# A hybrid attention, convolution and expert layer on eight cores: transfers in 16 KB pieces through a ring of seven units

## What was changed

The ring becomes seven units of 16 KB for each partition. A unit takes two weight tiles, side by side in a row of 16 KB, in one transfer of 2 MB; the host lays the weights out for it. (A unit of the latent weights, `kvq`, has rows of 15 KB and holds four k-tiles; the query weights `uq`, of three tiles, take a unit of two and one of one.) A unit is free when both of its tiles are used. The expert tables become one table whose row is `u` and then `v`, so that one gather of 16 KB rows brings both tiles. The last two tiles are fetched apart: both `u`, then the next to last `v`, then the last `v` in two halves. The third tile of the input, 16 rows, has a buffer of its own.

```diff
-RING = 15
+UNITS = 7
+UNIT = 2 * D
...
-STREAM = ([("x", t) for t in X_ORDER]
-          + [item for i in range(KT // 2) for item in (("ch", 2 * i), ("ch", 2 * i + 1), ("kvq", i))]
-          + [("uq", k) for k in range(QT)] + [("b", k) for k in range(KT // 2)] + [("uk", k) for k in range(2)]
-          + [("uv", k) for k in range(2)] + [("wo", k) for k in range(KT)] + [("pq", k) for k in range(KT)])
+TILE_WIDTH = {"ch": D, "kvq": 2 * KV_W, "uq": HEADS * D_QK, "b": D, "uk": D, "uv": D, "wo": D, "pq": D}
+N_TILES = {"ch": KT, "kvq": KT // 2, "uq": QT, "b": KT // 2, "uk": 2, "uv": 2, "wo": KT, "pq": KT}
+STREAM = ([("x", 0)] + [item for i in range(KT // 2) for item in ([("ch", i)] + ([("kvq", i // 2)] if i % 2 == 0 else []))]
+          + [("uq", i) for i in range(2)] + [("b", i) for i in range(KT // 4)] + [("uk", 0), ("uv", 0)]
+          + [("wo", i) for i in range(KT // 2)] + [("pq", i) for i in range(KT // 2)])
 N_LOADS = len(STREAM)
-STREAM += [("u", g) for g in range(TILES)] + [("v", g) for g in range(TILES)]
+STREAM += [("peer", g) for g in range(TILES)]
...
-        ring = sb("ring", [P, RING, D])
+        ring = sb("ring", [P, UNITS, UNIT])
+        x_meta = sb("x_meta", [P, D])
...
-        def wait_slot_free(eng, n):
+        def wait_unit_free(eng, n):
-            if n >= RING:
-                kind, k = STREAM[n - RING]
+            if n >= UNITS:
+                kind, i = STREAM[n - UNITS]
                 if kind == "x":
                     eng.wait_ge(hT_odd, KT // 2)
+                elif kind == "peer":
+                    eng.wait_ge(used["v"], i + 1)
                 else:
-                    eng.wait_ge(used[kind], k + 1)
+                    eng.wait_ge(used[kind], min(2 * (i + 1), N_TILES[kind]))
...
+            for n in range(1, N_LOADS):
+                kind, i = STREAM[n]
+                wait_unit_free(sp, n)
+                w = TILE_WIDTH[kind]
+                lo, hi = 2 * i * w, min(2 * (i + 1), N_TILES[kind]) * w
+                src = weights[kind][:, lo:hi] if kind == "uq" else weights[kind][i]
+                sp.dma_start(ring[:, n % UNITS, 0:hi - lo], src).then_inc(landed[n % UNITS], 16)
...
+            for g in range(LATE[0]):
+                if g % TOPK == 0:
+                    pool.wait_ge(rows_ready, g // TOPK + 1)
+                n = PLACE["peer", g]
+                wait_unit_free(pool, n)
+                gather(ring[:, n % UNITS, :], peer_uv[:, :], rows[:, g:g + 1], gathered[n % UNITS])
+
+            half_rows = peer_uv.rearrange("e (h n) -> (e h) n", h=2)
+            quarter_rows = peer_uv.rearrange("e (h n) -> (e h) n", h=4)
+            for i, g in enumerate(LATE):
+                wait_unit_free(pool, PLACE["peer", g])
+                gather(slot("u", g), half_rows, late_rows[:, i:i + 1], late_u_landed[i])
+            gather(slot("v", LATE[0]), half_rows, late_rows[:, 2:3], next_to_last_v_landed)
+            for h in range(2):
+                gather(slot("v", LATE[1])[:, h * D // 2:(h + 1) * D // 2], quarter_rows, late_rows[:, 3 + h:4 + h],
+                       last_v_landed[h])
...
+    def units(tiles):
+        n, _, w = tiles.shape
+        return tiles.reshape(n // 2, 2, P, w).transpose(0, 2, 1, 3).reshape(n // 2, P, 2 * w)
...
-    shared.update(peer_u=np.ascontiguousarray(a["peer_u"][0]), peer_v=np.ascontiguousarray(halves_first))
+    shared.update(peer_uv=np.concatenate([a["peer_u"][0], halves_first], axis=1))
```

More of the change, by code:

```diff
@@ L127, with build @@
 X_ORDER = (2, 0, 1)
-STREAM = ([("x", t) for t in X_ORDER]
-          + [item for i in range(KT // 2) for item in (("ch", 2 * i), ("ch", 2 * i + 1), ("kvq", i))]
-          + [("uq", k) for k in range(QT)] + [("b", k) for k in range(KT // 2)] + [("uk", k) for k in range(2)]
-          + [("uv", k) for k in range(2)] + [("wo", k) for k in range(KT)] + [("pq", k) for k in range(KT)])
+TILE_WIDTH = {"ch": D, "kvq": 2 * KV_W, "uq": HEADS * D_QK, "b": D, "uk": D, "uv": D, "wo": D, "pq": D}
[3 more added lines that the diff above has]
+          + [("wo", i) for i in range(KT // 2)] + [("pq", i) for i in range(KT // 2)])
 N_LOADS = len(STREAM)
-STREAM += [("u", g) for g in range(TILES)] + [("v", g) for g in range(TILES)]
+STREAM += [("peer", g) for g in range(TILES)]
 PLACE = {item: n for n, item in enumerate(STREAM)}
-def build(nc, x_all, early_in, rows_in, middle_in, weights, peer_u, peer_v, out):
+LATE = (TILES - 2, TILES - 1)
+def build(nc, x_all, early_in, rows_in, middle_in, weights, peer_uv, out):
     ctx = ExitStack()
@@ L180, in build @@
         key = sb("key", [P, 2, TOPK])
-        row_f, rows, last_rows = sb("row_f", [P, TOPK]), sb("rows", [P, TILES], U32), sb("last_rows", [P, 2], U32)
+        row_f, rows, late_rows = sb("row_f", [P, TOPK]), sb("rows", [P, TILES], U32), sb("late_rows", [P, 5], U32)
         gate, gsum = sb("gate", [P, TOPK]), sb("gsum", [P, 4])
@@ L215, in build @@
         ident, same_token = EARLY.cut(early, "ident"), EARLY.cut(early, "same_token")
-        landed = [sem(f"landed{s}") for s in range(RING)]
-        gathered = [sem(f"gathered{s}") for s in range(RING)]
+        landed = [sem(f"landed{s}") for s in range(UNITS)]
+        gathered = [sem(f"gathered{s}") for s in range(UNITS)]
+        x_landed = [sem(f"x_landed{t}") for t in range(len(KEY_TILES))]
+        late_u_landed = [sem(f"late_u{g}_landed") for g in LATE]
+        next_to_last_v_landed, last_v_landed = sem("next_to_last_v_landed"), [sem(f"last_v{h}_landed") for h in range(2)]
         early_loaded, rows_loaded, middle_loaded = sem("early_loaded"), sem("rows_loaded"), sem("middle_loaded")
@@ L255, in build, with slot, wait_gathered @@
         gelu_done, mixing_ready = sem("gelu_done"), sem("mixing_ready")
-        first_half_landed, first_half_done = sem("first_half_landed"), sem("first_half_done")
+        first_half_done = sem("first_half_done")
         out_ready, stored = sem("out_ready"), sem("stored")
-        def slot(kind, k, width=D):
-            return ring[:, PLACE[kind, k] % RING, 0:width]
-        def wait_landed(eng, kind, k):
[L263 to L268, removed]
-        def wait_slot_free(eng, n):
-            if n >= RING:
-                kind, k = STREAM[n - RING]
+        def slot(kind, k):
+            if kind == "x":
+                return ring[:, PLACE["x", 0] % UNITS, k * D:(k + 1) * D] if k < 2 else x_meta[:, :]
+            if kind in ("u", "v"):
+                lo = 0 if kind == "u" else D
+                return ring[:, PLACE["peer", k] % UNITS, lo:lo + D]
+            w = TILE_WIDTH[kind]
+            return ring[:, PLACE[kind, k // 2] % UNITS, k % 2 * w:(k % 2 + 1) * w]
+        def wait_landed(eng, kind, k):
+            n = PLACE[kind, k // 2]
+            eng.wait_ge(landed[n % UNITS], 16 * len([m for m in range(1, n + 1) if m % UNITS == n % UNITS]))
+        def wait_gathered(eng, g):
+            n = PLACE["peer", g]
+            eng.wait_ge(gathered[n % UNITS], 16 * len([m for m in range(N_LOADS, n + 1) if m % UNITS == n % UNITS]))
+        def wait_unit_free(eng, n):
+            if n >= UNITS:
+                kind, i = STREAM[n - UNITS]
                 if kind == "x":
                     eng.wait_ge(hT_odd, KT // 2)
+                elif kind == "peer":
+                    eng.wait_ge(used["v"], i + 1)
                 else:
-                    eng.wait_ge(used[kind], k + 1)
+                    eng.wait_ge(used[kind], min(2 * (i + 1), N_TILES[kind]))
         spread_banks = (0, 1, 2, 4, 5, 6, 7, 0, 1)
@@ L288, in kvq_part @@
         def kvq_part(k, lo, n):
-            return slot("kvq", k // 2, 2 * KV_W).rearrange("p (k n) -> p k n", k=2)[:, k % 2, lo:lo + n]
+            return slot("kvq", k // 2).rearrange("p (k n) -> p k n", k=2)[:, k % 2, lo:lo + n]
         block = ctx.enter_context(nc.Block())
@@ L294, in _ @@
         def _(sp):
[L296 to L306, removed]
+            for t in X_ORDER:
+                lo, rows_n = KEY_TILES[t]
+                sp.dma_start(slot("x", t)[0:rows_n, :], x_all[lo:lo + rows_n, :]).then_inc(x_landed[t], 16)
+            sp.dma_start(middle[:, :], middle_in[:, :]).then_inc(middle_loaded, 16)
+            for n in range(1, N_LOADS):
+                kind, i = STREAM[n]
+                wait_unit_free(sp, n)
+                w = TILE_WIDTH[kind]
+                lo, hi = 2 * i * w, min(2 * (i + 1), N_TILES[kind]) * w
+                src = weights[kind][:, lo:hi] if kind == "uq" else weights[kind][i]
+                sp.dma_start(ring[:, n % UNITS, 0:hi - lo], src).then_inc(landed[n % UNITS], 16)
             sp.wait_ge(out_ready, 1)
@@ L317, in _, with gather @@
                                   ).then_inc(blocks_made, 1)
-            half_rows = peer_v.rearrange("e (h n) -> (e h) n", h=2)
-            for kind, g in STREAM[N_LOADS:]:
-                if kind == "u" and g % TOPK == 0:
+            def gather(o, table, index, done):
```

(43 more changed lines are left out.)

## What the kernel has to compute

```python
h = layer_norm(concat([meta, x]), ln0_g, ln0_b)
proj = h @ w_in                                  # 2048 x 4032
c_q, c_kv, k_rope, b_gate, c_gate, h_conv = split(proj, [384, 512, 64, 1024, 1024, 1024])
o_attn = mla_attention(c_q, c_kv, k_rope, ...)   # 8 heads, w_uq, w_ukv
o_conv = short_conv(b_gate, c_gate, h_conv, conv_w)
mixed = concat([rms_norm(o_attn), rms_norm(o_conv)]) @ w_o
h = layer_norm(ALPHA * h + mixed, ln1_g, ln1_b)
q = (h @ w_query).reshape(T, 8, 2, 128)
idx, g = the best 16 of 128 x 128 experts for each token and head, and their softmax
a = gelu(einsum('thkd,td->thk', expert_u[idx], h))
f = einsum('thk,thkd->td', g * a, expert_v[idx])
h = layer_norm(ALPHA * h + f, ln2_g, ln2_b)
```

## Where the time went without the edit

| | before |
|---|---|
| time, median of 3 runs | 440.66 us (439.33 to 448.99) |
| profiled execution's own time | 440.07 us |
| its span, slowest core (core 6) | 438.3 us |
| spans of the eight cores | 436.3 to 438.3 us |
| granted TensorE clock, by core | 0.699 to 0.717 |
| busy share of the span: TensorE, VectorE, GpSimd, ScalarE | 60%, 31%, 14%, 12% |
| moved by the DMA engines | 143.51 MB, mean 327 GB/s, 20546 packets |
| weight queue of SyncE | 10832 packets, 75.77 MB, 51.3% of 16 engines |
| gather queue of GpSimd | 9360 packets, 67.11 MB, 44.9% of 16 engines |
| chain that ended last | DMA 43%, TensorE 37%, VectorE 14% |

### Its profile

One profiled execution on the slowest core, in us unless ns is written; L12 is line 12 of the kernel. 1 busy time (PEld: TensorE's weight loads), 2 busy tenths in 40 slices (PEclk: granted clock), 3 DMA queues, 4 the chain that ended last, 5 costly groups with the idle time before them and its releaser, 6 DMA issues.

```text
span 438.3 us, 4048 instructions; the slowest of 8 cores (436.3 to 438.3 us)
## 1 busy us (share of the span) xinstructions
PE 264.7 (60%) x1700; PEld 114.4 (26%) x1700; DVE 137.4 (31%) x262; ACT 51.0 (12%) x134; POOL 62.4 (14%) x70
## 2 busy tenths in 40 slices
PE   4999999999698899764854200000002666666664
PEld 1344444444254653131321100000001222212121
DVE  4623000000822300030350899997774000000002
ACT  2531000000413200000100112221112000000000
POOL 1000000000000000000037124443323233220000
PEclk9999999999969659866685655555555555555556
DMA  7999999999999999999999999999999999999991
GB/s 213 326 333 341 338 338 342 340 334 351 324 342 341 340 338 337 340 344 336 341 337 328 336 343 348 339 340 330 345 334 337 342 342 344 333 335 343 335 319 47
DMA packets 20546, 143.51 MB, mean 327 GB/s; under 512 B 2300, under 2 KB 2684, under 8 KB 4512
## 3 DMA queue, kind: packets, MB, share of 16 engines
q1 hardware_dynamic: 10832, 75.77, 51.3%
q0 software_dynamic: 9360, 67.11, 44.9%
q10 hardware_dynamic: 336, 0.37, 0.4%
HBM read 142.99 MB, written 0.26 MB: 327 GB/s over the span
## 4 chain that ended last, share of the span: by engine, by line
DMA 43%; PE 37%; DVE 14%; SPq 3%; issue 1%; ACT 1%; POOL 0%; DVEq 0%
DMA ring<-in_peer_v,rows 30%; DVE ring L1093 9%; DMA ring<-in_w_pq 8%; PE psum L396 7%; PE psum L388 7%; DMA ring<-in_w_wo 4%; PE psum L355 3%; SPq L306 3%; PE psum L378 3%; PE psum L555 3%; PE psum L439 2%; PE psum L413 2%; PE psum L670 1%; PE psum L398 1%; DMA early<-in_early 1%
## 5 line engine op out<-in xcount | busy, mean ns | idle before, releaser
L670 PE MATMUL psum<-ring,hT 128*32 128x256 f32 x496 | 60.0, 632 | 127.1 <-DMA ring<-in_peer_v,rows 127.1
L1093 DVE SCALAR_TENSOR_TENSOR ring<-ring,psum 128x2048 f32<-128x2048 f32 x32 | 71.7, 2284 | 9.4 <-DMA ring<-in_peer_u,rows 9.4
L326 POOL DMA_INDIRECT ring<-in_peer_u,rows x32 | 30.1, 941 | 255.7 <-DVE rows L1075 218.6
L670 PEld LDWEIGHTS psum<-ring,hT 128*32 128x32 f32 x496 | 21.2, 158 | 165.8 <-ACT hT L803 92.5
L326 POOL DMA_INDIRECT ring<-in_peer_v,rows x31 | 29.0, 936 | 64.4 <-PE psum L670 34.9
L396 PE MATMUL psum<-ring,hT 128*128 128x512 f32 x64 | 34.9, 626 | 0.0
L622 PE MATMUL psum<-ring,qpT 128*32 128x256 f32 x256 | 22.7, 499 | 19.5 <-DMA ring<-in_w_pq 18.9
L1099 DVE BATCH_NORM_STATS2 own_stats<-psum 128x6 f32<-128x256 f32 x1 | 0.4, 432 | 97.4 <-PE psum L679 97.4
L388 PE MATMUL psum<-ring,hT 128*64 128x512 f32 x128 | 30.7, 623 | 0.0
L942 DVE COPY qp<-psum 128x512 f32<-128x512 f32 x1 | 0.7, 691 | 70.7 <-PE psum L413 70.7
L355 PE MATMUL psum<-square,ckv 36*128 36x512 f32 (+1 forms) x18 | 15.3, 1044 | 6.5 <-POOL ckv L315 6.5
(11 more groups left out here) (197 smaller groups left out, 246.3 us busy)
## 6 DMA issues: line engine op xcount, KB each, us to landing
ring<-in_w_ch SPq DMA_DIRECT2D x16, 1024.0 KB, 23.2
ring<-in_w_wo SPq DMA_DIRECT2D x16, 1024.0 KB, 27.3
ring<-in_w_pq SPq DMA_DIRECT2D x16, 1024.0 KB, 32.5
ring<-in_w_b SPq DMA_DIRECT2D x8, 1024.0 KB, 21.4
ring<-in_w_kvq SPq DMA_DIRECT2D x8, 960.0 KB, 21.2
ring<-in_w_uq SPq DMA_DIRECT2D x3, 768.0 KB, 17.8
ring<-in_x_all SPq DMA_DIRECT2D x2, 1024.0 KB, 9.4
ring<-in_w_uk SPq DMA_DIRECT2D x2, 1024.0 KB, 15.1
```

The source lines that it names most:

```text
L326: pool.indirect_dma_start(ring[:, n % RING, :], None, table[:, :], bass.IndirectOffsetOnAxis(ap=rows[:, g:g + 1], axis=0)).then_inc(gather ...
L670: last = mm(ps[h][rows_of(j), 0:HALF_W], mixing[:, g, :], v_part(g)[:, j, h], start=False, stop=False)
L1093: nc.vector.scalar_tensor_tensor(out=slot("u", g), in0=slot("u", g), scalar=1.0, in1=h1_rows, op0=ALU.mult, op1=ALU.mult, accum_out=dot[:, ...
```

## Timing with the edit

New time over old: 1.0021, so close to no change.

The change made the kernel no faster. Timed side by side the changed kernel took 441.12 us in the median and the kernel before 439.61 us (24 runs each); the ratio is 1.0021, with a 95% interval of 1.0011 to 1.0031. In some executions of either kernel the cores of one die run at a lower clock and the time is 447 to 457 us: these are in the medians but not in the ratio, and since the first profile of the changed kernel was one of them, the profile shown here is that of a later execution, which took 441.38 us.

What follows compares the result with a forecast made beforehand. Transfers were taken to bound the kernel nearly everywhere, at about 340 GB/s. 440.7 us less 5.6, 2.5 and a share for a larger gain per piece gave about 431 us, range 423 to 442.

Steps and rivals of the forecast that it cites:

- bytes set the end: From 183.7 us to the last gather's landing at 429.0, bytes alone set the end: 83.9 MB in some 245 us.
- pieces of 16 KB move 2.3% faster: Query weights and expert gathers after 183.7 us: rate near 350 GB/s, 5.6 us won of 245, up to twice or nothing.
- the forecast's own formula: A fixed cost of about 380 bytes for each row, from 337 GB/s at 6 KB rows against 342 at 8 KB.
- the first half would still win 2.5 us: Before 183.7 us, where TensorE paces the first stage and the ring frees coarser units: 2 to 3 us won.
- The strongest other way: 16 KB pieces no faster, engines idle some 5 us near 110 and 166 us: 445 us; no separate chance given.
- the ends cost the same: The ends of the kernel (two late tiles, last half row) cost what they cost before.

## Review

### Why the prediction was wrong

Forecast were 431 us and a gain of 2.2%; measured were 441.1 us, a ratio of 1.0021 to the kernel before (interval 1.0011 to 1.0031). That lies just inside the top of the range, 423 to 442, but neither the forecast nor its sign came true. The main cause: what the change gains is only 2 to 3 us, all of it in the joined gathers, and the ring of seven units had 2.1 MB less asked for when the loader waited near 92 us for a unit of latent weights, so that the DMA engines ran dry there. By 115 us the slowest core had moved 1.9 MB less than in the kernel before, 5.6 us at 339 GB/s; 1.2 MB of it went between 80 and 100 us, where the engines stood idle, and 0.5 MB right behind, where they were busy at a lower rate. With the latent units loaded later and one more tile asked for ahead of a second wait of this kind, near 166 us, and all else as in the change, the ratio was 0.9948 (0.9928 to 0.9968).

**That bytes set the end: right.** In every kernel tried, the slowest core was one that had moved least at 260 us or within 0.1 MB of it. Against core 5 of the kernel before, core 5 of the changed kernel was 4.8 us late when the last output weight landed and 2.6 us late when the last gather did, and its span grew by 3.0 us.

**That pieces of 16 KB move 2.3% faster, worth 5.6 us, and more with luck: wrong, and the largest step.** It took a fixed cost for each row from one stretch of 7 us with 6 KB rows, 337 GB/s against 342 beside it on one core, and carried this cost on to 16 KB. Measured over 60 us and eight cores, the weights ran at 338.6 GB/s in 8 KB rows and at 338.6 GB/s in 16 KB rows, though the packets had halved. (From one profiled execution to the next the mean varies: 338.6 and 339.8 with 8 KB rows, 336.1 to 340.9 in four with 16 KB rows, never near 350.) The gathers rose from 338.3 to 342.8 GB/s, 1.3%, 2.6 us. With the gathers joined alone the kernel won 0.45%, and with the weights in units alone it lost 0.90%.

The stretch itself was no better a ground with more cores. There the eight cores of the kernel before gave 314 to 344 GB/s, 329 in the mean, against 339 between 20 and 85 us, and with the gathers joined alone, where the weights come as before, it was 328 against 340. So something did slow that stretch in both kernels, by 3%. By the bytes moved about half of it was 8 KB rows again, so the 6 KB rows are not shown to be the cause; and the forecast's own formula would have made of 329 against 339 a gain twice as large. What failed is carrying the cost of one short stretch over to rows of another size.

The Trainium skill, "DMA: Bandwidth & Descriptors", section Specifications, gives about 358 GB/s as the share of the memory's bandwidth for each core. That is 4 to 6% above the 338 to 343 GB/s seen here with all eight cores streaming, and the trace agrees with it as an upper bound only. The same page, section "Measured (HBM→SBUF, 128 partitions, SWDGE, issued from GpSimd)", has 341 GB/s for 1 MB and 425 GB/s for 16 MB on a core whose neighbour is idle. With eight cores streaming, going from 1 MB to 2 MB gave nothing here for the weights and 1.3% for the gathers.

**That the first half would still win 2.5 us: wrong in sign.** At 200 us the core that had moved least had moved 64.6 MB, for 66.0 before, which is 4.1 us less. The prediction saw the right mechanism, a latent unit held for four k-tiles and the value projection's unit held to 166 us, and put the first at 110 us, the last of four such waits. There the bytes asked for, 36 MB, just suffice. One such wait earlier, near 92 us, they do not: 29.7 MB are asked for and done. The check has to be made at every wait of the kind. The pieces of it were at hand: the loader's four waits of 55.9 us, and the times at which the kernel before asked for the gate weights (two tiles at 77.5 us, the rest from 92.9 us on).

**The strongest other way** (16 KB pieces no faster, some 5 us of idle engines, 445 us) was nearer than the forecast. With the weights in units alone this is what happened, 444.25 us; in the whole change the joined gathers took part of it back. The second dry stretch that it named, at 166 us, appeared only once the first was gone: with the latent units loaded later, three cores ran dry there.

**That the ends cost the same: right.** From the landing of the last gathers in the chain to the last instruction it was 9.3 us before (429.0 to 438.3) and is 9.4 us after (430.2 to 439.6), each on its slowest core.

Still open: why the joined gathers run faster and the weights do not. Every profile with joined gathers has them at 342 to 345 GB/s, the two with `u` and `v` apart at 338 and 339. But joining changes four things at once: the rows are twice as long, each gather brings 2 MB, there are half as many, and `u` and `v` come in turn instead of all `u` first. No run tells these apart, so that the length of the rows does it is not shown.

### What to carry to other kernels

When transfers bound a kernel, a ring is measured in bytes asked for at each moment when the loader is held, not in its size. For every wait, add up the bytes ahead of it, divide by the rate, and compare with the time of the release. Coarser units leave less ahead: here 29.7 MB instead of 31.8, by one tile of ring and one half-filled unit. A repair at the first dry point may show nothing until the next one is repaired too. And a rate from a few microseconds is no ground for a forecast of 2%, on one core or on eight: here the mean of eight would have misled more. Compare long stretches, and try the new row size before counting on it.

### What the runs showed of the hardware

- After the dry stretch all eight cores moved only 306 to 327 GB/s between 100 and 115 us (mean 311, against 339 before) while their engines were busy all the time, also the cores that had hardly been idle. With the same units in another order and no dry stretch it was 338 to 346 GB/s. So a full busy share does not mean full rate, and about 0.4 MB, 1.3 us, of the loss arose here. What slows the packets was not tested.
- The odd cores ran dry for some 3 to 4 us at 92 us and the even cores hardly (278, 269, 278 and 279 GB/s against 337 to 342 between 80 and 100 us). In the kernel before odd and even cores did not differ there (333 to 340). TensorE released the loaders of the even cores at 91.1 to 91.6 us and those of the odd ones at 92.6 to 94.1.
- While others stood idle, single cores moved far more than 340 GB/s: from 94 to 96 us the four even cores 377 to 442 GB/s and the odd ones 28 to 164; in the kernel with the latent units loaded later, from 166 to 170 us, core 0 moved 397 GB/s and core 1 115. The windows are short and their rates rough, but they speak against a limit of some 340 GB/s in a core's own engines. That cores share what limits them fits this and was not tested.
